# B0 and B1 step by step from the first x tile, the fourth B turn inside K, and x weighed ahead of a subtraction

### Which function is being tuned?

```python
proj = x @ w_in
z, xbc, dt, q, k, v, gates = jnp.split(proj, IN_SPLITS, axis=-1)
xbc, conv_state = causal_dwconv(xbc, conv_prev, conv_w, conv_b)   # then silu
xs, bm, cm = jnp.split(xbc, [D_INNER, D_INNER + SSM_GROUPS * D_STATE], axis=-1)
dt = jax.nn.softplus(dt.astype(f32) + dt_bias.astype(f32))
y, h_last = ssd_scan(xs_h, dt, a, bm, cm, ssm_h0)
y = gated_rms_norm(y + xs_h * d_skip, z, ssm_norm_w)
attn_out = attend(q, k, v, sb_logit_bias) @ w_attn_br
mixed = sigmoid(g_ssm) * (y @ w_ssm_br) + sigmoid(g_attn) * attn_out
x = layer_norm(ALPHA * x + mixed @ w_out, ln1_g, ln1_b)
x = layer_norm(ALPHA * x + jnp.square(relu(x @ w_up)) @ w_down, ln2_g, ln2_b)
```

### Which lines change?

The weights of B0 and B1 are loaded, rounded and split in two halves of four k each, with the first x tile between B0's and B1's first halves; the first x tile is split in two column pieces (0 to 514, 514 to 1026). TensorE does B1's step k right behind B0's step k instead of three later. The warming matmuls go from 14 to 18. The split of B2's and B3's weights and the first convolution move ahead of parts of dt's arithmetic on ScalarE and VectorE, and GpSimd stores dt's sums after the fourth pair of key pages instead of after the first. The turns of B2 and B3 move from behind Q1 and Q6 to behind Q3 and into K, and the turns of dt and of the key pages move some steps later in K. In each slot VectorE weighs x before it subtracts the attention sums.

```diff
--- before.py
+++ after.py
@@ -85,8 +85,9 @@
 DT_PIECES = [(0, 256), (256, 512), (512, 768), (768, NT)]
-LAG = 3
-ZEROS = 14
+FIRST = KT // 2
+XHALF = 514
+ZEROS = 18
 RING = 5
@@ -253,6 +254,7 @@
         s_xh, s_xl, s_wh, s_wl = sem("s_xh"), sem("s_xl"), sem("s_wh"), sem("s_wl")
+        s_wa = [sem("s_wa0"), sem("s_wa1")]
         s_ptab, s_pidx = sem("s_ptab"), sem("s_pidx")
@@ -314,6 +316,10 @@
+        def halves(i):
+
+            return i + 1 + min(i + 1, 2)
+
         def evacuated(o):
@@ -329,17 +335,26 @@
                 if old in SPLIT and place[u] < RING:
-                    sp.wait_ge(s_wl, SPLIT.index(old) + 1)
+                    sp.wait_ge(s_wl, halves(SPLIT.index(old)))
                 elif old is not None:
...
+            def load_half(n, half):
+
+                lo, hi = FIRST * half, FIRST * half + FIRST
+                u = U_B + n
+                sp.dma_start(tile_at(u)[:, lo:hi, :].rearrange("p k n -> p (k n)"),
+                             w_in[u - 1][:, 128 * lo:128 * hi]).then_inc(s_w[place[u]] if half else s_wa[n], 16)
+
             sp.dma_start(wdt, wdt_in).then_inc(s_w[0], 16)
-            load(U_B)
+            load_half(0, 0)
             for k in range(KT):
-                if k == LAG + 1:
-                    load(U_B + 1)
+                if 1 <= k <= 2:
+                    load_half(k - 1, 1)
                 sp.dma_start(xin[k], x_in[:, k, :]).then_inc(s_x[k], 16)
+                if k == 0:
+                    load_half(1, 0)
             sp.dma_start(headp[:, :], headp_in).then_inc(s_par, 16)
@@ -387,7 +402,7 @@
-                pe.wait_ge(s_wl, SPLIT.index(u) + 1)
+                pe.wait_ge(s_wl, halves(SPLIT.index(u)))
                 for n in range(3):
@@ -429,26 +444,29 @@
             pe.wait_ge(s_w[0], 16)
-            for k in range(KT + LAG):
-                if k < KT:
-                    pe.wait_ge(s_x[k], 16)
-                    op = dt_step(k)
-                    if k == KT - 1:
-                        op.then_inc(s_unit, 1)
-                    if k == 0:
-                        pe.wait_ge(s_wl, 1)
-                    pe.wait_ge(s_xl, k + 1)
-                    for n in range(3):
-                        op = k_step(U_B, 3, k, n)
-                    if k == KT - 1:
-                        op.then_inc(s_unit, 1)
-                if k >= LAG:
-                    if k == LAG:
-                        pe.wait_ge(s_wl, 2)
-                    for n in range(3):
-                        op = k_step(U_B + 1, 0, k - LAG, n)
-                    if k == KT + LAG - 1:
-                        op.then_inc(s_unit, 1)
+
+            def second(k):
+
+                pe.wait_ge(s_wl, 2 + 2 * (k >= FIRST))
+                for n in range(3):
+                    op = k_step(U_B + 1, 0, k, n)
+                return op
+
+            for k in range(KT):
+                pe.wait_ge(s_x[k], 16)
+                op = dt_step(k)
+                if k == KT - 1:
+                    op.then_inc(s_unit, 1)
+                pe.wait_ge(s_wl, 1 + 2 * (k >= FIRST))
+                for n in range(3):
+                    pe.wait_ge(s_xl, k + 2 if k or n else 1)
+                    op = k_step(U_B, 3, k, n)
+                if k == KT - 1:
+                    op.then_inc(s_unit, 1)
+                elif k < KT - 2:
+                    second(k)
+            second(KT - 2)
+            second(KT - 1).then_inc(s_unit, 1)
             pe.wait_ge(s_cst, 16)
@@ -469,10 +487,8 @@
                 own_tokens(U_Q + n, PS[:, 3 + n % 3, 0:W])
-                if n == 1:
+                if n == 3:
                     turn_b(2)
-                if n == KT - 2:
-                    turn_b(3)
@@ -515,12 +531,14 @@
                 if i == 1:
+                    turn_b(3)
+                elif i == 5:
                     turn_dt()
-                elif i % 2 == 1 and 3 <= i < 19:
-                    turn_keys(i // 2 - 1)
-                    if i == 13:
+                elif i % 2 == 0 and 6 <= i < 22:
+                    turn_keys(i // 2 - 3)
+                    if i == 16:
                         key_logits(0)
-                elif i == 21:
+                elif i == 23:
                     key_logits(1)
@@ -530,7 +548,7 @@
-                if i == 2:
+                if i == 6:
                     pe.wait_ge(s_dd, 2)
@@ -778,7 +796,8 @@
                 act.wait_ge(s_x[k], 16)
-                nc.scalar.copy(xh[:, k, :], xin[k]).then_inc(s_xh, 1)
+                for lo, hi in ((0, XHALF), (XHALF, NT)) if k == 0 else ((0, NT),):
+                    nc.scalar.copy(xh[:, k, lo:hi], xin[k][:, lo:hi]).then_inc(s_xh, 1)
@@ -803,32 +822,42 @@
-            split_w(U_B)
+            def split_half(n, half):
+
+                act.wait_ge(s_w[place[U_B + n]] if half else s_wa[n], 16)
+                rows = slice(FIRST * half, FIRST * half + FIRST)
+                nc.scalar.copy(wh[:, n, rows, :], tile_at(U_B + n)[:, rows, :]).then_inc(s_wh, 1)
+
+            split_half(0, 0)
             for k in range(KT):
+                if 1 <= k <= 2:
+                    split_half(k - 1, 1)
                 split_x(k)
-                if k == LAG:
-                    split_w(U_B + 1)
+                if k == 0:
+                    split_half(1, 0)
             act.preload_act_table_set("natural_log_exp_and_others")
...
             fn(headp[:, 1:2], headp[:, 1:2], ACT.Exp).then_inc(s_dta, 1)
+            split_w(U_B + 2)
+            act.wait_ge(s_convp, 16)
+            act.wait_ge(s_unit, U_B + 1)
+            keep_raw(0, 16, 3)
             act.wait_ge(s_dt, 1)
...
             fn(dte, dte, ACT.Exp, scale=-1.0).then_inc(s_dta, 1)
-            split_w(U_B + 2)
-            act.wait_ge(s_convp, 16)
-            act.wait_ge(s_unit, U_B + 1)
-            keep_raw(0, 16, 3)
+            act.preload_act_table(ACT.Silu)
+            conv_silu(0, bown[:, 0, :])
+            act.wait_ge(s_unit, U_B + 2)
+            keep_raw(1, 17, 0)
+            split_w(U_B + 3)
+            act.preload_act_table_set("natural_log_exp_and_others")
             act.wait_ge(s_dt, 2)
...
             fn(dtu, dtl, ACT.Exp, scale=-1.0).then_inc(s_dta, 1)
-            split_w(U_B + 3)
             act.preload_act_table(ACT.Silu)
-            conv_silu(0, bown[:, 0, :])
-            act.wait_ge(s_unit, U_B + 2)
-            keep_raw(1, 17, 0)
             conv_silu(1, bown[:, 1, :])
@@ -845,10 +874,9 @@
-            for n in range(4):
-                keep_q(n)
-            conv_silu(3, bown[:, 3, :])
-            for n in range(4, KT):
+            for n in range(KT):
+                if n == KT - 1:
+                    conv_silu(3, bown[:, 3, :])
                 keep_q(n)
@@ -1089,12 +1117,20 @@
                 i = SPLIT.index(u)
-                dve.wait_ge(s_wh, i + 1)
+                dve.wait_ge(s_wh, halves(i))
                 tt(wl[:, i % SETS], tile_at(u), wh[:, i % SETS].bitcast(F32), ALU.subtract).then_inc(s_wl, 1)
...
             def split_x(k):
-                dve.wait_ge(s_xh, k + 1)
-                tt(xl[:, k, :], xin[k], xh[:, k, :].bitcast(F32), ALU.subtract).then_inc(s_xl, 1)
+                for n, (lo, hi) in enumerate(((0, XHALF), (XHALF, NT)) if k == 0 else ((0, NT),)):
+                    dve.wait_ge(s_xh, k + 2 if k or n else 1)
+                    tt(xl[:, k, lo:hi], xin[k][:, lo:hi], xh[:, k, lo:hi].bitcast(F32), ALU.subtract).then_inc(s_xl, 1)
+
+            def split_half(n, half):
+
+                dve.wait_ge(s_wh, 2 * half + n + 1)
+                rows = slice(FIRST * half, FIRST * half + FIRST)
+                tt(wl[:, n, rows, :], tile_at(U_B + n)[:, rows, :], wh[:, n, rows, :].bitcast(F32),
+                   ALU.subtract).then_inc(s_wl, 1)
@@ -1137,6 +1175,10 @@
+            split_w(U_B + 2)
+            dve.wait_ge(s_convp, 16)
+            conv(0, 16)
+
             e, u, l, w = dte, dtu, dtl, dtv
@@ -1144,9 +1186,9 @@
             tt(w, e, w, ALU.subtract).then_inc(s_dt, 1)
-            split_w(U_B + 2)
-            dve.wait_ge(s_convp, 16)
-            conv(0, 16)
+            split_w(U_B + 3)
+            keep_b(0)
+            conv(1, 17)
             dve.wait_ge(s_dta, 5)
@@ -1165,9 +1207,6 @@
                                  ALU.mult, ALU.add).then_inc(s_dt, 1)
-            split_w(U_B + 3)
-            keep_b(0)
-            conv(1, 17)
             keep_b(1)
@@ -1177,8 +1216,8 @@
             conv(3, 19)
+            split_w(U_K)
             keep_b(3)
-            split_w(U_K)
             split_w(U_K + 1)
@@ -1299,6 +1338,9 @@
                     dve.wait_ge(s_far, t // 2 + 1)
+
+            def attention_logs(t):
+
                 tt(zb, zb, lb, ALU.subtract).then_inc(s_sub, 1)
@@ -1362,6 +1404,7 @@
                     weigh_x(t - 1)
+                attention_logs(t)
                 if t % 2 and t + 1 < XT:
@@ -1501,20 +1544,20 @@
-            pool.wait_ge(s_xl, KT)
+            pool.wait_ge(s_xl, KT + 1)
             pool.wait_ge(s_unit, U_DT + 1)
...
```

(4 more changed lines are left out.)

### What does the profiler show before the change?

The page is one execution under the profiler, slowest core; times in us unless marked ns, Lnnn a source line. Parts: engine busy times, 40 slices in busy tenths (PEclk is TensorE's granted clock), DMA queues, the critical chain, the costliest instruction groups (busy, mean ns, idle before and its releaser), DMA issues.

```text
span 705.3 us, 12695 instructions; the slowest of 8 cores (689.8 to 705.3 us)
## 1 busy us (share of the span) xinstructions
PE 675.5 (96%) x5236; PEld 634.5 (90%) x5236; DVE 354.8 (50%) x550; ACT 305.9 (43%) x527; POOL 206.8 (29%) x328
## 2 busy tenths in 40 slices
PE   5999997799999999999999999999999999999995
PEld 3889985799889998989998998989999999999994
DVE  3377642006787787779777877777102023000013
ACT  3363303114577767667677676656410023110001
POOL 0026307103135343353444433443210122220011
PEclk7999999799999999999999999999999999999998
DMA  8643844107412222222112221224999999999920
GB/s 216 216 135 89 207 140 123 57 1 152 114 30 62 79 79 73 70 81 79 41 58 75 80 79 64 79 79 111 323 336 296 339 294 266 301 291 295 291 89 31
DMA packets 36265, 102.65 MB, mean 146 GB/s; under 512 B 4944, under 2 KB 12656, under 8 KB 36208
## 3 DMA queue, kind: packets, MB, share of 16 engines
q1 hardware_dynamic: 27184, 92.37, 42.7%
q10 hardware_dynamic: 6912, 4.20, 3.0%
q0 software_dynamic: 2112, 5.27, 2.7%
HBM read 98.83 MB, written 2.99 MB: 144 GB/s over the span
## 4 chain that ended last, share of the span: by engine, by line
PE 76%; DVE 12%; ACT 6%; issue 3%; DMA 1%; SPq 0%; DVEq 0%
PE PS L699 28%; PE PS L378 9%; PE PS L380 8%; PE PS L379 8%; PE PS L417 6%; ACT work L769 5%; PE PS L630 4%; PE PS L423 4%; DVE work L1295 3%; PE PS L616 2%; DVE work L1286 2%; DMA work<-x 1%; DVE work L1272 1%; PE PS L599 1%; DVE xs L1116 1%
## 5 line engine op out<-in xcount | busy, mean ns | idle before, releaser
L378 PE MATMUL PS<-xh,wh 128*128 128x342 f32 x576 | 195.4, 339 | 6.9 <-issue 3.8
L380 PE MATMUL PS<-xh,wl 128*128 128x342 f32 x576 | 185.8, 323 | 3.4 <-issue 3.4
L379 PE MATMUL PS<-xl,wh 128*128 128x342 f32 x576 | 186.7, 324 | 1.1 <-issue 1.0
L378 PEld LDWEIGHTS PS<-xh,wh 128*128 128x128 f32 x576 | 110.4, 192 | 24.8 <-issue 22.5
L769 ACT ACTIVATE work<-work 128x1024 f32<-128x1024 f32 (+5 forms) x82 | 77.4, 946 | 91.5 <-DVE work L1408 56.3
L380 PEld LDWEIGHTS PS<-xh,wl 128*128 128x128 f32 x576 | 110.6, 192 | 2.6 <-issue 2.6
L379 PEld LDWEIGHTS PS<-xl,wh 128*128 128x128 f32 x576 | 110.8, 192 | 1.0 <-issue 1.0
L1116 DVE SCALAR_TENSOR_TENSOR xs<-raw,convp_sb,xs 128x1028 f32<-128x1028 f32 x60 | 78.1, 1301 | 2.1
L417 PE MATMUL PS<-xo,ring 128*128 128x129 f32 (+1 forms) x448 | 54.0, 275 | 0.0
L1460 DVE SCALAR_TENSOR_TENSOR work<-work,PS 128x129 f32<-128x129 f32 x8 | 2.3, 289 | 101.0 <-PE PS L699 101.0
L417 PEld LDWEIGHTS PS<-xo,ring 128*128 128x128 f32 x448 | 52.0, 191 | 0.5 <-issue 0.4
(11 more groups left out here) (229 smaller groups left out, 1097.8 us busy)
## 6 DMA issues: line engine op xcount, KB each, us to landing
ring<-w SPq DMA_DIRECT2D x92, 512.0 KB, 5.9
late<-w SPq DMA_DIRECT2D x72, 512.0 KB, 6.1
work<-x SPq DMA_DIRECT2D x4, 513.0 KB, 11.3
big<-x SPq DMA_DIRECT2D x4, 513.0 KB, 14.6
big<-cum_scr ACTq DMA_DIRECT2D x16, 128.0 KB, 3.5
kT_v<-h ACTq DMA_DIRECT2D x16, 64.0 KB, 3.1
hl<-hlast POOLq DMA_DIRECT2D x16, 64.0 KB, 2.0
hd<-kT_v ACTq DMA_DIRECT2D x16, 64.0 KB, 3.4
```

The lines of the kernel that those rows point to most:

```text
L378: mm(out, w_hi, hi, start=start, stop=False)
L379: mm(out, w_hi, lo, start=False, stop=False)
L380: return mm(out, w_lo, hi, start=False, stop=stop)
```

### What were the times without the change?

| what | value |
| --- | --- |
| median of 3 runs | 709.22 us (707.82 to 785.68) |
| the profiled execution's own time | 707.23 us |
| its span on the slowest core (core 3) | 705.3 us |
| spans of cores 0 to 3 | 700.6, 703.9, 704.7, 705.3 us |
| spans of cores 4 to 7 | 689.8, 693.6, 695.0, 691.8 us |
| TensorE busy | 675.5 us (96%) |
| VectorE, ScalarE, GpSimd busy | 354.8, 305.9, 206.8 us |
| chain that ended last, by engine | PE 76%, DVE 12%, ACT 6% |

### What was expected?

TensorE was taken as the bound, busy 675.5 of 705.3 us. Gains of 4.2 + 2.8 + 1.8 = 8.8 us led from 709.2 to 700.4 us, with 693.5 to 706 us in 8 of 10 cases.

### Faster or slower?

Run time went down by 0.95%.

The changed kernel takes 700.34 us (median of 4 runs, 699.97 to 701.66), the kernel before 708.52 us beside it; the ratio is 0.9905, with a 95% interval from 0.9879 to 0.9931. That is 0.7 to 1.2% faster. The two medians differ by 8.2 us, but the ratio stands for about 6.7 us, and the two profiled executions (707.23 and 700.62 us) differ by 6.6 us.

A forecast was written before the change was run, and what follows sets the result against it.

The forecast's parts named there:

- start: First x tile and B0/B1: earlier B0, B1's steps filling gaps and a held clock win 4.2 us.
- B2: Ahead of B2: splitting its weights before dt's arithmetic removes a TensorE wait of 1.0 us.
- Q and K: Fourth B turn inside K: removes 1.0 us of waiting for Silu and 0.8 us for K's weights.
- slots: State's waits for weighed x, 2.2 us in all: x comes one subtraction earlier, counted as 1.8 us.
- The earlier first tile: Start: splitting the first x tile and B0's weights lets B0 start 2.0 us earlier.
- the 1.5 us put on it: Start, 10 to 17 us: the clock, 0.50 before, may hold; held some 3 us, counted as 1.5 us.
- The rival: TensorE's stall at 120 to 145 us: twice as long, about 713 us; vanished, near 691 us; no chance given.

### Why was the prediction right in its time and wrong in three of its terms?

**What made the kernel faster.** Two things, over 4 us each in their own stretch. First, TensorE comes to Q0, the first unit behind the B units, 4.6 us earlier (70.0 to 65.4 us, mean of 8 cores), because B0 and B1 start sooner and B2's weights are split before dt's arithmetic. Putting the old start back moved Q0 2.0 us later. Putting dt's arithmetic back moved it 5.9 us later, with one wait of 3.8 us ahead of B2 on core 3 and the clock at 0.50 behind it. Second, in the slots (the 16 repeated stages, each with one state update) x is weighed ahead of the subtraction. That shortens the stretch from the first to the last state update from 303.6 to 300.5 us, and the one ahead of it by 1.1 us. With the old order alone 303.6 us came back, and the die without the stall took 689.7 instead of 686.4 us. Against that stand 1.0 us lost ahead of K1, the second key unit, and 1.1 us behind the last state update, the latter unexplained.

**The sum, and luck.** 709.2 - 8.8 = 700.4 us was forecast and 700.34 us measured, but the gain itself was smaller: 6.7 us by the ratio of 0.9905, 6.5 us by the span of the slowest core (705.3 to 698.8 us). The 709.2 us was the median of three executions, of which one took 785.68 us; the profiled one took 707.23 us. So some 2 us of the match came from the number that the sum started at. The terms were 4.2 (start), 1.0 (B2), 1.8 (Q and K) and 1.8 us (slots); measured were 4.6 for the first two together, -1.0 for the third and 4.2 us for the fourth, and the 1.1 us lost at the end had no term. The rest of the match is errors that cancel.

**Start and B2: 5.2 us forecast, 4.6 us measured.** The earlier first tile was right: B0 was to start 2.0 us earlier, and it does so by 2.3 us on the mean of 8 cores (13.5 to 11.2 us). That the clock might hold was right too: its granted share from 10 to 17 us went from 0.50 to 1.00 on core 3. The step that failed is the 1.5 us put on it. With 14 instead of 18 warming matmuls the clock fell again, to 0.76 on core 3 and 0.54 on core 2, and Q0 began only 0.4 us later, the last transpose of key pages, inside the first key unit K0, 0.1 us later. The sum priced a faster clock as if TensorE were the limit, while x's tiles were: at full clock core 3 waits 1.7 us for the DMA of the first x tile and 1.8 us in two waits for remainders of x. The Trainium skill, "TensorE: Matmul & The Clock Gate", section "What's actually happening", says that "the default state is throttled, and activity releases the throttle"; the fall to 0.50 behind the 3.8 us wait, and the 0.50 behind the pause ahead of the first x tile in the kernel before, agree. That pause, on core 3:

```profile
PE PS L404 <- DMA work<-x: 4.0, 1, 4.0
```

**The move of dt's arithmetic: priced at the wait in the old trace, 1.0 us.** In the old trace B1 ended so late that B2's weights were only 1.0 us behind it. With the new start and dt's arithmetic in its old place B1 ends 3.6 us earlier (41.26 instead of 44.86 us on core 3), and TensorE waits 3.8 us. The term stands for what the kernel before lost there, but a wait that is read from the old trace says nothing of what the part is worth beside its companion.

**Turns, Q and K: 1.8 us forecast, 1.0 us lost.** The forecast was that the wait for Silu (1.0 us) and the wait for K0's weights (0.8 us) would go, as the fourth B turn moves into K. The step that failed is that nothing would come in their place. There is a misreading in it too: the Silu wait stood ahead of the third B turn, B2's, which ran behind Q1. ScalarE does B2's Silu, the copies of B3's sums and then the copy that clears Q0's bank, in this order. With the turn moved behind Q3, TensorE no longer waits for the first of these but, ahead of Q3, 1.5 us for the last, on seven of eight cores by its releaser (core 3 shows the same 1.5 us without one). With the turns put back the 1.5 us went and a Silu wait of 2.0 us came. The wait for K0's weights grew from 0.8 to 2.5 us on core 3 (from 1.3 to 1.8 us on the mean of 8 cores), for it is a DMA that sets it. The chain of the changed kernel there (start us, us, what):

```profile
75.11 1.59 PE PS L432 x15
76.70 5.57 DMA ring<-w
82.29 1.05 ACT wh L795
83.37 1.24 DVE wl L1121
84.74 0.63 PE PS L393
```

The weights of K are loaded into places that Q's units free, and land 5.57 us later; taking a turn out of the time between only turns work into waiting. Last, the key logits moved two steps towards the end of K0, and K1 writes the bank that ScalarE must first read: it waits 1.5 us instead of 0.3 us. With the turns and logits back in their old places that wait was 0.3 us, and TensorE's product of attention weights and value pages came about 1 us earlier (139.4 us, against 140.4 to 140.8 us in three kernels with the new places). That the kernel ends earlier by it is not shown.

**Slots: 1.8 us forecast, 4.2 us measured.** The mechanism was right, and the exponential behind the subtraction never became a wait of TensorE: from 170 to 500 us cores 3 and 4 of the changed kernel show three waits, of 0.4, 0.3 and 0.2 us, none of them for it. What was mis-sized is the term itself, taken from the 2.2 us that the waits showed. From 200 to 300 us, the order alone makes 760 instead of 750 matmuls, at busy times of 100.00 and 99.50 us. A matmul's end is modelled, and so a short wait can hide in its busy time. The distance between repeated instructions (303.6 us) shows what the waits don't.

**The rival: the stall beside the value gathers.** The forecast's strongest rival was that TensorE's stall from 120 to 145 us, beside GpSimd's gathers of the value pages, would double or vanish. On the slowest core it did neither. It costs a stalled core about 12 us: from the last transpose of key pages to the product with the value pages, core 3 takes 51.2 us and core 4 39.1 us in the changed kernel. In the kernel before it hit all of die 0 in full or in part (47.6 to 51.5 us); after, cores 1 and 3 in full (51.0 and 51.2 us), cores 0 and 2 hardly (39.7 and 41.0 us). Core 3 is the slowest in both kernels and has the stall in full in both, so the kernel gained only what its own program gained. Starting the gathers 13.7 us later moved the gaps 12.3 us later (from 117.0 to 129.3 us) and did not remove them, so they follow the gathers, or the little work that stands behind them on GpSimd and moved with them. What the gathers take from TensorE was not tried. The gaps have no releaser in the profile and lie between matmuls that wait for nothing. The Trainium skill, "Runtime: NRT & Kernel Launch", section "Instruction fetch mechanics", says that an engine's sequencer streams its instructions through a DMA queue of its own; a stream held up by the gathers would look like this, but no run here shows that it is so.

### What carries over to other kernels?

Price each part of a change against the order that the other parts leave behind, not against the old trace: a wait of 1.0 us became one of 3.8 us when only the part ahead of it was made faster. Before counting a wait as won, look what the same engine does next and hands over: the wait for Silu only gave way to one for the next bank. A clock that is held was worth 0.4 us at most here, where data were awaited. Take the starting number from executions that agree with each other, or a forecast can be right by 2 us of luck. In repeated stages read the distance between the same instruction of one round and the next; busy shares and waits understated here what a shorter dependency gives.

### What did the runs show of the hardware?

- Behind the start of 16 gathers of pages on GpSimd's queue TensorE has gaps of up to 2.6 us between matmuls that wait for nothing. On the stalled cores that were read they begin 11 to 14 us into the gathers, and they cost a core about 12 us with the low clock behind them (granted clock 0.50 from 123 to 131 us on core 3). They hit the cores of one die above all, in part or in full: die 0 on one chip, die 1 on another, in execution after execution. In the changed kernel's four executions cores 1 and 3 took 695.6 to 699.5 us and no other core more than 687.9 us.
- Behind a wait of 3.8 us on TensorE (41.26 to 45.10 us) the granted clock fell to 0.50, and only after the work had begun again: 1.00 from 44 to 46 us, 0.50 from 46 to 48 us. The price of this wait was the wait and 11 matmuls that started 0.29 us apart instead of 0.16 us.
